# Low halves of seventeen weight units made by VectorE instead of GpSimd

## The edit

GpSimd no longer makes low halves of `proj1` and `wo`. VectorE makes unit 3 ahead of the first norm's root, unit 4 after the scaling of tile 2 and ahead of the first step, unit 5 in step 0, the unit `t + 3` in the step after the one in which tile `t` closed (behind `attn`, ahead of the scaling and rotation of closed tiles), and the fourth unit of `wo` ahead of the heads' norms. VectorE's wait for GpSimd's last unit ahead of `add_tiles("wo", ...)` is gone. GpSimd's later part (`proj2` and the second block) is as before.

```diff
--- before.py
+++ after.py
@@ -696,9 +696,6 @@
                     ins_ = pool.tensor_tensor(to[:, :, b:2 * b], src[:, :, b:2 * b], mid, ALU.subtract)
                 ins_.then_inc(diff_ready, 1)
 
-            pool.wait_ge(unit_split, len(START_UNITS))
-            split_units("proj1", len(START_UNITS), UNIT["proj1"][1])
-            split_units("wo", 0, SLOTS)
             pool.wait_ge(unit_split, UNIT["proj2"][0] + SLOTS)
             split_units("proj2", SLOTS, LEAD2 + 3)
 
@@ -1974,6 +1971,7 @@
 
 
             dve.wait_ge(const_loaded, 32)
+            split_unit(LEAD1)
             rsqrt("norm1")
             dve.wait_ge(trig, 2)
             v.tensor_tensor(cos[:, :], cos[:, :], rstd[:, :], ALU.mult).then_inc(cos_scaled, 1)
@@ -2041,6 +2039,7 @@
             rotate(0)
             rotate(1)
             take_tile1(LEAD1 - 1)
+            split_unit(LEAD1 + 1)
 
             dve.wait_ge(lam_exp, 1)
             step(v.tensor_tensor(small[:, 5:6], small[:, 4:5], small[:, 3:4], ALU.subtract))
@@ -2073,6 +2072,10 @@
                 if a - 1 in POOL_AT:
                     g = POOL_AT[a - 1]
                     low(SPLIT["mix1"] + POOL_ORDER.index(g), mix_lo[:, g, :], mix_hi[:, g, :])
+                if a == 0:
+                    split_unit(LEAD1 + 2)
+                for t in closed(FILL1[a - 1]) if a else ():
+                    split_unit(t + 3)
                 if a < ATT_STEPS:
                     for t in closed(FILL1[a]):
                         take_tile1(t)
@@ -2086,8 +2089,8 @@
                     for t in closed(FILL1[a - 1]):
                         if TILES1[t][0] == "p":
                             pool_difference(t)
+            split_unit(UNIT["wo"][0] + 3)
             norm_heads("head", o1, lambda h: prm("attn_norm_g", h), SPLIT["mix1"] + 4, mix_hi, mix_lo)
-            dve.wait_ge(unit_split, UNIT["wo"][0] + SLOTS)
             add_tiles("wo", "norm2", ("norm2", "norm_ffn_g"))
             scaled_done("norm2", "up1")
```

## The program it belongs to

```python
def first_block(x, positions, norm_mix_g, w_in, ...):
    h = rmsnorm(x, norm_mix_g[l])
    proj = h @ w_in[l]                      # [512, 1024] @ [1024, 2048]
    p, q, k, v = jnp.split(proj, ...)
    pool_out = multiscale_pool(p, pool_w[l], pool_scale[l])
    q = apply_rope(...q, cos, sin); k = apply_rope(...k, cos, sin)
    attn_out = diff_attention(q, k, v, lam, lam_init, attn_norm_g[l])
    mix = jnp.concatenate([pool_out, attn_out], axis=-1) @ w_o[l]
    x = x + mix
    ...
```

## Baseline

| | |
|---|---|
| median of three runs | 1935.6 us (1935.48 to 1938.15) |
| the profiled execution | 1933.82 us, span 1932.0 us |
| busy share of the span, PE / DVE / ACT / POOL | 95% / 59% / 34% / 10% |
| 40 to 80 us: PE, DVE, ACT, POOL busy of 40 us | 34.00, 23.75, 12.75, 9.48 (granted clock 0.91) |
| 80 to 120 us | 37.29, 27.81, 14.64, 9.53 (1.00) |
| 120 to 160 us | 37.05, 24.65, 17.04, 10.93 (1.00) |
| 160 to 200 us | 37.07, 22.12, 16.95, 3.60 (1.00) |

### Its profile

How to read it: one execution, slowest core, us unless ns; L and a number is a source line. 1 busy time by engine, 2 the same in 40 slices (tenths; PEclk the granted TensorE clock), 3 DMA queues, 4 the chain that set the end, 5 groups by cost and what they waited for, 6 DMA issues and landing times.

```text
span 1932.0 us, 23661 instructions
## 1 busy us (share of the span) xinstructions
PE 1828.7 (95%) x8380; PEld 1480.2 (77%) x8380; DVE 1137.7 (59%) x1726; ACT 656.0 (34%) x979; POOL 194.2 (10%) x145
## 2 busy tenths in 40 slices
PE   6999999999999999999999997899898999999985
PEld 4677888888888888888776775678676888888864
DVE  6665588886435555522443786699666655542266
ACT  5333333332322222222333334554453322222242
POOL 1221000000000000000033334345000000000000
PEclk9999999999999999999999999999998999999997
DMA  4676322323222222332221333131341322232211
GB/s 154 61 84 42 118 89 98 98 98 112 91 92 88 96 92 95 105 105 94 77 87 66 104 121 114 61 110 55 112 143 55 105 98 98 98 122 90 92 66 54
DMA packets 55460, 180.62 MB, mean 93 GB/s; under 512 B 6336, under 2 KB 7104, under 8 KB 55392
## 3 DMA queue, kind: packets, MB, share of 16 engines
q1 hardware_dynamic: 43344, 157.33, 24.2%
q10 hardware_dynamic: 12048, 22.40, 7.4%
HBM read 167.65 MB, written 12.06 MB: 93 GB/s over the span
## 4 chain that ended last, share of the span: by engine, by line
PE 77%; DVE 13%; DMA 3%; ACT 3%; issue 3%; ACTq 0%; SPq 0%; DVEq 0%; POOL 0%
PE bank L753 20%; PE bank L755 20%; PE bank L754 20%; PE bank L775 2%; PE bank L777 2%; PE bank L776 2%; DMA raw<-in_w_proj 2%; PE bank L849 2%; DVE score L2269 2%; PE bank L850 1%; PE bank L851 1%; DVE best L2268 1%; PE bank L824 1%; PE bank L791 1%; DVE chunk L1924 1%
## 5 line engine op out<-in xcount | busy, mean ns | idle before, releaser
L1238 ACT ACTIVATE w_hi<-raw 128x1024 fp32r<-128x1024 f32 (+2 forms) x281 | 304.4, 1087 | 735.3 <-PE bank L755 627.4
L753 PE MATMUL bank<-a_hi,w_hi 128*128 128x512 f32 x1256 | 494.8, 394 | 11.2 <-DVE w_lo L1827 3.9
L755 PE MATMUL bank<-a_hi,w_lo 128*128 128x512 f32 x1256 | 491.0, 391 | 0.0
L754 PE MATMUL bank<-a_lo,w_hi 128*128 128x512 f32 x1256 | 490.7, 391 | 0.0
L1827 DVE TENSOR_TENSOR w_lo<-raw,w_hi 128x1024 fp32r<-128x1024 f32 (+2 forms) x222 | 284.1, 1280 | 255.9 <-ACT w_hi L1238 242.4
L753 PEld LDWEIGHTS bank<-a_hi,w_hi 128*128 128x128 f32 x1256 | 237.1, 189 | 72.6 <-issue 17.7
L755 PEld LDWEIGHTS bank<-a_hi,w_lo 128*128 128x128 f32 x1256 | 236.9, 189 | 49.9
L754 PEld LDWEIGHTS bank<-a_lo,w_hi 128*128 128x128 f32 x1256 | 237.3, 189 | 48.5
L664 POOL TENSOR_TENSOR w_lo<-raw,w_hi 128x1024 fp32r<-128x1024 f32 x49 | 117.8, 2407 | 1057.9 <-ACT w_hi L1238 1057.9
L753 PE MATMUL bank<-h_hi,w_hi 128*128 128x512 f32 x568 | 221.0, 389 | 0.0
L754 PE MATMUL bank<-h_lo,w_hi 128*128 128x512 f32 x568 | 221.0, 389 | 0.0
(11 more groups left out here) (297 smaller groups left out, 2203.1 us busy)
## 6 DMA issues: line engine op xcount, KB each, us to landing
raw<-in_w_up SPq DMA_DIRECT2D x132, 512.0 KB, 3.4
raw<-in_w_down SPq DMA_DIRECT2D x48, 704.0 KB, 4.1
raw<-in_w_proj SPq DMA_DIRECT2D x59, 512.0 KB, 3.5
raw<-in_w_wo SPq DMA_DIRECT2D x8, 512.0 KB, 4.2
raw<-in_w_branch SPq DMA_DIRECT2D x16, 256.0 KB, 2.7
gates_in<-spill ACTq DMA_DIRECT2D x16, 256.0 KB, 3.2
raw<-in_w_out SPq DMA_DIRECT2D x8, 512.0 KB, 3.5
raw<-in_w_ple SPq DMA_DIRECT2D x8, 512.0 KB, 3.5
```

Source lines behind the costliest of these rows:

```text
L753: mm(dst[:, :], wh, hi[:, k, :], start=(first and c == 0), stop=False)
L754: mm(dst[:, :], wh, lo[:, k, :], start=False, stop=False)
L755: step = mm(dst[:, :], wl, hi[:, k, :], start=False, stop=(last and c == n - 1))
L1238: fn(w_hi[:, slot, 0:size], raw[:, slot, 0:size], ACT.Copy).then_inc(unit_high, 1)
```

## Forecast, written ahead of the run

The prediction took TensorE as the bound of the attention steps, busy some 37 of each 40 us. Terms of -1.45, -2, -0.7, +1.2 and +1 us were summed to -2 us, giving 1933.6 us, range 1930.3 to 1937.0 us.

## Measured

New time over old: 1.0043, so close to no change.

The changed kernel is slower. Over 11 runs of each the kernel before took 1932.71 us (median; 1929.91 to 1938.15) and the changed one 1941.38 us (1937.30 to 1945.02): a ratio of 1.0043, 95% interval 1.0031 to 1.0056, or 8.7 us more. The profiled execution spans 1937.6 us, 5.6 us more than the one of before. Nearly all of that is there by the end of the attention steps: the transposes of the last step begin at 174.61 us before and at 179.91 us after, 5.3 us later.

A forecast was written before the change was run, and what follows sets the result against it.

The forecast's parts named there:

- low halves are made a tile or more ahead of their use: In the attention steps, VectorE's low halves come a tile or more early, so TensorE shouldn't wait for them.
- the term of +1 us for a low half in the last steps: In the last attention steps, one low half costs +1 us, as little projection work is left to cover it.
- VectorE to stretch less once GpSimd is silent: Some VectorE operations stretch while GpSimd makes low halves: cos scaling 2.13 against 0.68 us, later pool sums 1380 against 684 ns.
- the sum of VectorE's savings: In the attention steps, savings of 1.45, 2 and 0.7 us on VectorE, counted as time won for the kernel.
- Cos: The scaling of cos, ahead of the first keys that TensorE waits for, gets quicker: -1.45 us.
- The half ahead of the first maxima: The low half ahead of the first step's maxima, where TensorE and ScalarE wait in turn, costs +1.2 us.
- The keys: Keys that VectorE rotates beside GpSimd in the attention steps get quicker: -0.7 us, an estimate.
- The pool sum: The pool's later sums lose 4.2 us over six beside GpSimd; about 2 us ends in a late attention row: -2 us.
- The strongest way to the other side: Low halves ahead of rotations and maxima delay four or five steps by 1.2 us each, nothing won: +5 us, 1940.5 us.
- In the steps between: Most low halves land where VectorE would idle, in the steps behind attention rows and ahead of tiles TensorE hasn't finished.

## Afterwards

### Why the prediction was wrong

The prediction was 0.1% less, 1933.6 us with 1937.0 us as the upper end of its range, and 0.10 for a slower kernel. The change made it 8.7 us slower (1941.38 against 1932.71 us; ratio 1.0043, 1.0031 to 1.0056). The 1933.6 us was reckoned from 1935.6 us for the kernel before, the median of three runs; over 11 runs that kernel took 1932.71 us. The sign was wrong, and not only the number.

**The main cause: one of the seventeen low halves came too late, and the stop cost TensorE its clock.** The prediction said that low halves are made a tile or more ahead of their use, so that TensorE wouldn't wait for them. That is the step that failed, and with it the term of +1 us for a low half in the last steps, which the prediction allowed for because little projection work is left there. TensorE waits for no other low half in the attention steps; up to step 13 they have projection blocks left. It does wait for the third unit of the output projection, which the change puts behind the attention rows of step 14: step 14 has no projection block left, and TensorE begins with three output tiles at once, so the half is wanted in the step in which it is made. GpSimd, which had nothing else to do, began it at 158.85 us, as soon as the high half was there; in the changed kernel the high half was there at 160.30 us and VectorE began the low half at 165.59 us. TensorE waited 3.20 us, and the matmuls behind ran at 1.2 GHz, 0.63 us instead of 0.39 us each. With that half alone moved to VectorE in the old kernel, the time rose by 0.29% (0.16% to 0.42%), or 5.6 us; with that half alone moved one step forward in the changed kernel, the loss fell from 0.43% to 0.16% (0.06% to 0.27%).

**The freed time was real, but where it came first a store decided.** The prediction expected VectorE to stretch less once GpSimd is silent: it did. The scaling of cos went from 2.13 to 0.69 us, and the pool's later sums from 1.38 to 0.69 us on average. The Trainium skill says so too: "GPSIMD Engine Reference", section "1. Specifications", has GpSimd's SBUF interfaces shared with VectorE, in contention with VectorE's instructions that run in a 2-port perf mode or have two SBUF inputs. For two SBUF inputs the trace agrees: beside a low half on GpSimd at 106.52 to 108.88 us the product of a PSUM bank and `sin` took 0.69 us, as elsewhere, and the sum of two SBUF tensors behind it 0.86 us instead of 0.69 us. By step 5 the changed kernel was 1.55 us ahead, but at step 6 it was 0.76 us behind. There a weight load runs beside a 320 KB store of bias rows; in both kernels it was there 15.0 us after the store's issue. ScalarE waited for it ahead of its copy of the transposed attention rows (`attn_t`), and TensorE for ScalarE. The prediction took the sum of VectorE's savings as TensorE's; the missing part is a path through DMA and ScalarE that VectorE doesn't shorten. The trace of the kernel before already had it, as 2.4 us of TensorE's waits for `attn_t`, which the prediction left out beside the keys and the attention rows. "DMA: Bandwidth & Descriptors", section "Queues, rings and completion order", of the Trainium skill says that a DMA engine takes turns between the queues it has work for; the runs agree that the store slowed the load (13.0 us to landing beside it, 3.3 to 3.5 us where the stores write 2.5 KB instead of 320 KB), and don't show in which turns.

**A wait that grew cost more than its length.** TensorE's stop ahead of step 6 went from 0.90 to 3.22 us, most of it time that it had won earlier and that by itself would have cost nothing. Yet after the stop the granted clock fell, in some executions: step 6 took 8.76 us before, 10.37 us in the changed kernel and 11.83 us in the changed kernel with two halves moved to better places (the third unit of `wo` to the end of step 13, the fifth unit of the projection behind the first step's maxima). The prediction had no term for the clock. That the rest of the loss comes by way of the long stores, and not from VectorE's load as such (its low halves take 304.8 us in the whole kernel instead of 284.1 us), is shown by two kernels whose bias stores write one row of 2.5 KB instead of 320 KB (the shift of the second block's bias is left out) and which have no such stop: with long stores the kernel with the two halves moved is at 1.0019 (1.0009 to 1.0030) of the old one; with short stores it is at 0.9978 (0.9967 to 0.9989), against 0.9991 (0.9980 to 1.0002) for the old one with short stores. That the stop and the lost clock make up all of the rest is argued and not shown: in the traces the price goes from 0 to 3.1 us, and its mean over many executions wasn't measured.

**Term by term.** Cos: put at -1.45 us ahead of the first scores, measured -0.27 us, which is within the scatter of a few tenths between executions, because TensorE's rotation ended last there instead. The half ahead of the first maxima: put at +1.2 us, and the second scores came 4.92 us after the first instead of 3.78 us, +1.14 us; with that half moved behind the maxima 3.18 us in one execution, and 3.89 us in another with a lower clock there (granted 0.74 instead of 0.83 from 40 to 60 us). It was right in size, and it also issued the first store later (58.08 against 57.53 us), from which the next weight loads were paced. The keys: put at -0.7 us; their waits fell from 6.3 to 5.3 us, but half of that is the first keys' wait, which belongs to cos, and 0.47 us is the others'. The pool sum: put at -2 us, the right size from the wrong operation. The late attention row, a wait of 1.87 us ahead of step 5, lay behind a product of 2.04 us and a scaling of 2.57 us beside GpSimd (0.16 and 0.49 us without), not behind a sum of the pool. It came from where GpSimd's work happened to fall: in the old kernel with short stores GpSimd's halves fall elsewhere and the wait isn't there. The gain went into the longer wait for `attn_t` (4.4 instead of 2.4 us). The other 2.4 us by which the waits for attention rows fell (4.7 to 0.5 us in all) are not a gain, because TensorE came to steps 14 and 15 late. The last steps: put at +1 us, measured 3.20 us of waiting and the lower clock. The strongest way to the other side (five steps delayed by 1.2 us each, 1940.5 us) had nearly the right time for the wrong reason. In the steps between, the halves did lie in idle time: with short stores and the two halves moved, it was 96.74 us from step 2 to step 14, in the old kernel with short stores 97.12 us. These 0.4 us are also all that the quicker VectorE was worth in those steps.

### What to carry to other kernels

Before work moves from an idle engine to a busy one that goes through its program in order, look for the piece that is wanted soonest, not at the average lead: here one of seventeen had less than a step, and it made most of the loss. A saving is worth what the path that ends next allows; look at what the following waits of the other engines are for (here a weight load behind a store), and expect the saving to turn up as a longer wait there. When a stop of TensorE becomes three times as long, price its clock behind the stop too. And before a saving is put down to an operation, look which stretched operation the late one stands behind: here it wasn't the one with the largest sum.

### What the runs showed of the hardware

- The granted clock fell after stops of TensorE of 2.96 to 3.22 us, but not after one of 3.26 us: of three executions with nearly the same stop ahead of step 6, one kept 1.00 through the stretch, one had eight matmuls at the lower level, and one was at the lower level for most of 7 us (0.51 from 91 to 98 us). Step 6 took 8.78, 10.37 and 11.83 us in them; the kernels of the first two are alike up to that point, the third has one low half elsewhere.
- Eight stores of 320 KB issued in a row by ScalarE kept its queue for 69.81 us, and its next instruction, which had nothing to do with them, came 69.27 us late. Spread over every second step the same stores took ScalarE's queue 0.49 to 0.58 us each.
- A store of 320 KB (one row copied 128 times) took 13.7 us to land, and a weight load of 512 KB issued under 2 us behind it 13.0 us; beside stores of 2.5 KB the loads took 3.3 to 3.5 us.
- VectorE makes a low half of 128x1024 in 1.22 us, GpSimd in 2.4 us; while GpSimd worked at 74.94 to 79.69 us, one scaling of 128x512 on VectorE took 2.57 us instead of 0.49 us, and a product of 128x1 2.04 us instead of 0.16 us.
